# Strassen's seven products for the up projections of three SwiGLU parts

### Which function is being tuned?

```python
D_MODEL, SEQ, D_FF = 1024, 512, 2816

def _modulate(xn, shift, scale):
    return xn * (1.0 + scale) + shift

def _swiglu(x, w_in, w_out):
    a, b = jnp.split(x @ w_in, 2, axis=-1)
    return (jax.nn.silu(a) * b) @ w_out
```

### What does the change do?

Ten of the eleven pairs of hidden tiles in each of the three parts are computed by Strassen's scheme: the weights of a pair are taken as 2 x 2 blocks (even or odd input tiles, first or second output tile), the input as 2 x 2 blocks (even or odd tiles, first or second 256 tokens), and seven products of sums replace eight. The first pair stays plain. The sums of the input are made once for each part; those of the weights for each pair by VectorE, in the slab buffers and one further buffer Z. Each product is 4 blocks deep, 256 tokens wide, and is made for the gate and for the value. ScalarE copies four of the results of each out of PSUM (kept), VectorE adds them, and TensorE goes on adding in some of the banks. The second tile of a pair is finished within the program of the next pair (tail). The parts are cut in 12 and 10 tiles in place of 11 and 11.

The parts of the diff stand in this order: memory, TensorE (fast_pair), ScalarE (split, input_forms, fast_pair), VectorE (split, input_forms, fast_pair), SyncE.

```diff
+PARTS = ((0, 12), (12, 10))
+FAST = tuple(range(1, 11))
+FORMS = ("11", "12", "s2", "s1", "s3", "s4", "22")
...
+        if key in ("s01", "s10", "s11"):
+            return [(self.odd if i % 2 else self.even)[h][:, 256 * (i // 2):256 * (i // 2) + 256] for h in range(2) for i in range(8)]
...
+    def source(self, kind, r):
+
+        return self.Z if kind == "s1" else self.st[(r + {"12": 1, "s4": 1, "s3": 2, "22": 3}.get(kind, 0)) % NST]
...
+    def fast_pair(self, key, p, up):
+        m, w = self.m, self.w
+        g, n0, r0 = 2 * p, self.cur.at // 8, len(self.specs) // 8
+        for row, k in ((0, 0), (0, 1), (1, 0), (1, 1)):
+            self.specs += [(*up, c128((2 * i + k) * 128), c128(at + (g + row) * 128)) for at in (0, DFF) for i in range(4)]
+        self.plan += [(kind, r0) for kind in FORMS]
+        self.freed += [("sum", n0 + 5), ("lo", n0 + 5), ("lo", n0 + 4), ("lo", n0 + 6)]
+        self.cur.at += 56
+        ring = tuple(range(8))
+        def plain_form(k, h):
+            return [[t[2 * i + k][:, part(h)] for i in range(4)] for t in (m.HH, m.HL)]
+        def turned_form(t):
+            w.wait_ge("form lo", key, t)
+            return [[a[t][:, 256 * i:256 * i + 256] for i in range(4)] for a in (m.TH, m.TL)]
+        for step, kind in enumerate(FORMS):
+            n = n0 + step
+            w.wait_ge("lo", n)
+            s = n % NWS
+            hi, lo = plain_form(*{"11": (0, 0), "12": (1, 0), "s4": (1, 1)}[kind]) if kind in ("11", "12", "s4") else turned_form(("s1", "s2", "s3", "22").index(kind))
+            for x, name in enumerate(("gate", "val")):
+                bank = ("A", "B", "A", "E", "A", "E", "A")[step]
+                out = (key, name, bank, g)
+                if step in (0, 1, 3):
+                    b = self.bank(out, ring)
+                else:
+                    b = m.ps[self.banks[out]]
+                    w.wait_ge("kept", key, g, x, (None, None, 0, None, 1, 2, 3)[step])
+                for i in range(4):
+                    cols = slice(512 * x + 128 * i, 512 * x + 128 * i + 128)
+                    wh, wl = m.wh[s][:, cols], m.wl[s][:, cols]
+                    self.mm(b[:, 0:256], wh, hi[i], i == 0 and step in (0, 1, 3), False)
+                    self.mm(b[:, 0:256], wh, lo[i], False, False)
+                    self.mm(b[:, 0:256], wl, hi[i], False, i == 3, *([("q", key, g, x, step)] if i == 3 else []), *([("used", n)] if x and i == 3 else []))
...
-        if n < self.slabs:
-            self.w.wait_ge("slab", n)
+        if n < len(self.plan):
+            kind, r = self.plan[n]
+            if kind[0] == "s":
+                self.w.wait_ge("sum", n)
+            else:
+                self.w.wait_ge("slab", r + {"12": 1, "22": 3}.get(kind, 0))
             if n >= NWS:
                 self.w.wait_ge("used", n - NWS)
-            wh, st = (split_columns(a, n in self.narrow) for a in (self.m.wh[n % NWS], self.m.st[n % NST]))
+            wh, st = (split_columns(a, kind == "plain" and r in self.narrow) for a in (self.m.wh[n % NWS], self.m.source(kind, r)))
             self.act(wh, st, ACT.Copy, ("hi", n))
...
+    def input_forms(self, key):
+        for t in range(4):
+            self.w.wait_ge("form", key, t)
+            self.act(self.m.TH[t], self.m.TF[t], ACT.Copy, ("form hi", key, t), scale=-1.0 if t == 1 else 1.0)
+            yield
...
+    def fast_pair(self, key, p, j):
+        m, w, g = self.m, self.w, 2 * p
+        def keep(step, k, bank):
+            for x, name in enumerate(("gate", "val")):
+                w.wait_ge("q", key, g, x, step)
+                self.act(m.kept[x][k], self.ps(key, name, bank, g)[:, 0:256], ACT.Copy, ("kept", key, g, x, k))
+        for step in range(7):
+            finish(self.spend(8))
+            if step == 0:
+                self.finish_pair()
+            if step in (0, 2, 3, 4):
+                keep(step, {0: 0, 2: 1, 3: 2, 4: 3}[step], "E" if step == 3 else "A")
+        w.wait_ge("c1", key, g, 0)
+        self.act(m.c1[0], m.c1[0], ACT.Silu, (key, "silu", g))
+        w.wait_ge(key, "f", g)
+        self.half((key, "f", g), m.c1[0], m.AH[j])
+        def tail():
+            if g >= 2:
+                w.wait_ge("lo", key, "f", g - 1)
+            w.wait_ge("q", key, g, 0, 6)
+            self.act(m.y2[:, part(0)], self.ps(key, "gate", "A", g)[:, 0:256], ACT.Silu, ("free", (key, "gate", "A", g)), scale=-1.0)
+            w.wait_ge("c22", key, g, 0)
+            self.act(m.y2[:, part(1)], m.c22[0], ACT.Silu, (key, "silu", g + 1), scale=-1.0)
+            w.wait_ge(key, "f", g + 1)
+            self.half((key, "f", g + 1), m.y2, m.AH[j + 1])
+        self.tail = tail
...
             self.tt(wl, st, wh, SUB, ("lo", n))
+            s = [m.st[(r + k) % NST] for k in range(4)]
+            if kind == "11":
+                w.wait_ge("slab", r + 2)
+                w.wait_ge("slab", r + 3)
+                self.tt(m.Z, s[2], s[3], ADD, ("sum", n + 3))
+            if kind == "12":
+                w.own()
+                self.tt(s[2], s[2], s[0], ADD, ("sum", n + 3))
+                self.tt(s[0], s[0], m.Z, ADD, ("sum", n + 1))
+            if kind == "s2":
+                w.own()
+                self.tt(s[1], s[1], s[0], ADD, ("sum", n + 3))
...
+    def input_forms(self, key, l, sub):
...
+        def low(t):
+            w.wait_ge("form hi", key, t)
+            if t == 1:
+                self.stt(m.TL[t], T[t], -1.0, m.TH[t].bitcast(F32), MUL, SUB, ("form lo", key, t))
+            else:
+                self.tt(m.TL[t], T[t], m.TH[t].bitcast(F32), SUB, ("form lo", key, t))
+        pairs = m.mod[l][:, at:at + 8].rearrange("p (i k) -> p i k", k=2)
+        w.own()
+        self.tt(m.dsh, pairs[:, :, 1], pairs[:, :, 0], SUB)
+        self.tt(T[0], e0, e1, SUB, ("form", key, 0))
+        w.own()
+        cols = [slice(256 * i, 256 * i + 256) for i in range(4)]
+        for i, c in enumerate(cols):
+            self.stt(T[1][:, c], T[0][:, c], shift(i), o1[:, c], ADD, ADD, *([("form", key, 1)] if i == 3 else []))
+        yield
+        for i, c in enumerate(cols):
+            self.stt(T[2][:, c], o1[:, c], m.dsh[:, i:i + 1], e1[:, c], ADD, SUB, *([("form", key, 2)] if i == 3 else []))
+        w.own()
+        for i, c in enumerate(cols):
+            self.stt(T[3][:, c], T[1][:, c], shift(i), o0[:, c], SUB, SUB, *([("form", key, 3)] if i == 3 else []))
+        yield
+        for t in (1, 0, 2, 3):
+            if t == 1:
+                w.own()
+            low(t)
+            yield
...
+    def fast_pair(self, key, p, j):
+        m, w, g = self.m, self.w, 2 * p
+        def summed(out, kept, x, name, bank, step, *points):
+            w.wait_ge("kept", key, g, x, kept)
+            w.wait_ge("q", key, g, x, step)
+            self.tt(out, m.kept[x][kept], self.ps(key, name, bank, g)[:, 0:256], ADD, ("free", (key, name, bank, g)), *points)
+        for step in range(7):
+            finish(self.spend(8))
+            if step == 0:
+                self.finish_pair()
+            for x, name in enumerate(("gate", "val")):
+                if step == 1:
+                    summed(m.c1[x][:, part(0)], 0, x, name, "B", 1)
+                if step == 4:
+                    w.wait_ge("kept", key, g, x, 3)
+                    w.wait_ge("kept", key, g, x, 2)
+                    self.tt(m.c22[x], m.kept[x][3], m.kept[x][2], ADD, ("c22", key, g, x))
+                if step == 5:
+                    summed(m.c1[x][:, part(1)], 1, x, name, "E", 5, ("c1", key, g, x))
+        w.wait_ge(key, "silu", g)
+        w.own()
+        self.tt(m.c1[0], m.c1[0], m.c1[1], MUL, (key, "f", g))
+        self.rest((key, "f", g), m.c1[0], m.AH[j], m.AL[j])
+        def tail():
+            w.wait_ge(key, "silu", g + 1)
+            self.stt(m.y2[:, part(1)], m.c22[1], -1.0, m.y2[:, part(1)], MUL, MUL)
+            w.wait_ge("q", key, g, 1, 6)
+            self.stt(m.y2[:, part(0)], self.ps(key, "val", "A", g)[:, 0:256], -1.0, m.y2[:, part(0)], MUL, MUL, ("free", (key, "val", "A", g)), (key, "f", g + 1))
+            self.rest((key, "f", g + 1), m.y2, m.AH[j + 1], m.AL[j + 1])
+        self.tail = tail
...
-        for n in range(self.slabs):
+        for n in range(len(self.freed)):
             if n >= NST:
-                w.wait_ge("lo", n - NST)
+                w.wait_ge(*self.freed[n - NST])
             self.e.dma_start(m.st[n % NST], self.wst[n]).then_inc(*w.landed(f"slab_load{n % NST}", ("slab", n)))
```

More of the change, by code:

```diff
@@ L310, in __init__ @@
         self.f = [r(f"f{i}", 512) for i in range(3)]
+        self.TH, at = self.sb("TH", 4096, F32R, self.base), (self.base + 8 * t4, r.at[0])
+        self.TH = [self.TH[:, 1024 * k:1024 * k + 1024] for k in range(4)]
+        self.TF, self.TL = ([a[:, 1024 * k:1024 * k + 1024] for a in (self.sb(f"{n}{i}", 2048, dt, at[i]) for i in range(2)) for k in range(2)]
+                            for n, dt in (("TF", F32), ("TL", F32R)))
+        r.at[0] += 4 * t4
```

(175 more changed lines are left out.)

### What does the profiler show before the change?

How to read it: one execution, slowest core, us unless ns; L and a number is a source line. 1 busy time by engine, 2 the same in 40 slices (tenths; PEclk the granted TensorE clock), 3 DMA queues, 4 the chain that set the end, 5 groups by cost and what they waited for, 6 DMA issues and landing times.

```text
span 3326.3 us, 47255 instructions
## 1 busy us (share of the span) xinstructions
PE 3285.8 (99%) x20115; PEld 2688.0 (81%) x20115; DVE 1819.3 (55%) x3063; ACT 1290.9 (39%) x2160; POOL 118.7 (4%) x211
## 2 busy tenths in 40 slices
PE   8999999999999999999999999999999999999998
PEld 6878767888888888887778888888888877788887
DVE  6575764678666655665655533353334565553333
ACT  5233565335344422334543322242223455342222
POOL 1000000101000011100000000000000000000000
PEclk9999999999999999999999999999999999999999
DMA  4011103655544365643112222322323321223222
GB/s 157 22 58 31 39 27 107 222 177 196 183 146 137 131 226 202 241 140 100 47 55 95 96 95 95 101 90 96 101 96 109 105 76 45 83 89 101 95 97 69
DMA packets 101730, 364.10 MB, mean 109 GB/s; under 512 B 11776, under 2 KB 13888, under 8 KB 100880
## 3 DMA queue, kind: packets, MB, share of 16 engines
q1 hardware_dynamic: 77040, 272.14, 24.5%
q0 software_dynamic: 24480, 88.95, 8.1%
HBM read 358.94 MB, written 2.10 MB: 109 GB/s over the span
## 4 chain that ended last, share of the span: by engine, by line
PE 93%; DVE 4%; ACT 2%; issue 0%; DMA 0%; POOL 0%; DVEq 0%; ACTq 0%; POOLq 0%
PE ps_run L459 91%; PE ps_run L849 1%; DVE wl L2054 1%; ACT nrm L1267 1%; DVE nrm L2061 0%; ACT wh L1267 0%; PE ps_run L1118 0%; ACT HH L1267 0%; DVE HL L2061 0%; DVE msk L2058 0%; ACT bias L1267 0%; DVE X L2061 0%; DMA vec<-vec 0%; DVE L L2270 0%; DVE HL L2054 0%
## 5 line engine op out<-in xcount | busy, mean ns | idle before, releaser
L459 PE MATMUL ps_run<-HH,wh 128*128 128x512 f32 (+1 forms) x2776 | 1063.3, 383 | 10.0 <-DVE nrm L2061 3.0
L459 PE MATMUL ps_run<-HH,wl 128*128 128x512 f32 (+1 forms) x2776 | 1045.7, 377 | 0.0
L459 PE MATMUL ps_run<-HL,wh 128*128 128x512 f32 (+1 forms) x2776 | 1043.8, 376 | 0.5 <-DVE HL L2054 0.5
L2054 DVE TENSOR_TENSOR wl<-st,wh 128x1024 fp32r<-128x1024 f32 (+1 forms) x511 | 622.2, 1218 | 710.9 <-ACT wh L1267 710.9
L1267 ACT ACTIVATE wh<-st 128x1024 fp32r<-128x1024 f32 (+1 forms) x511 | 534.7, 1048 | 712.9 <-PE ps_run L459 711.2
L459 PEld LDWEIGHTS ps_run<-HH,wh 128*128 128x128 f32 x2776 | 522.5, 188 | 113.9 <-DVE HL L2061 4.5
L459 PEld LDWEIGHTS ps_run<-HL,wh 128*128 128x128 f32 x2776 | 522.7, 188 | 96.8 <-issue 3.8
L459 PEld LDWEIGHTS ps_run<-HH,wl 128*128 128x128 f32 x2776 | 522.3, 188 | 96.4
L459 PE MATMUL ps_run<-AH,wh 128*128 128x512 f32 (+1 forms) x1167 | 446.5, 383 | 0.0
L459 PE MATMUL ps_run<-AH,wl 128*128 128x512 f32 (+1 forms) x1167 | 440.8, 378 | 0.0
L459 PE MATMUL ps_run<-AL,wh 128*128 128x512 f32 (+1 forms) x1167 | 440.6, 378 | 0.0
(11 more groups left out here) (426 smaller groups left out, 3320.2 us busy)
## 6 DMA issues: line engine op xcount, KB each, us to landing
st<-wst SPq DMA_DIRECT2D x511, 512.0 KB, 3.3
mb<-ada POOLq DMA_DIRECT2D x144, 512.0 KB, 4.6
cw<-cw POOLq DMA_DIRECT2D x4, 1024.0 KB, 6.3
X<-xT SPq DMA_DIRECT2D x8, 256.0 KB, 5.8
X<-xT POOLq DMA_DIRECT2D x8, 256.0 KB, 4.1
out<-X SPq DMA_DIRECT2D x16, 128.0 KB, 1.8
kc<-kc POOLq DMA_DIRECT2D x1, 1073.5 KB, 7.0
mb<-cond POOLq DMA_DIRECT2D x2, 512.0 KB, 6.7
```

Source lines behind the costliest of these rows:

```text
L459: i = self.e.matmul(out, lhsT, rhs, start=start, stop=stop, skip_group_check=True)
L2054: self.e.tensor_tensor(out, a, b, op).then_inc(*self.w.done(*points))
```

### How long did it take before?

| | before |
|---|---|
| median of 3 runs | 3326.79 us (3325.61 to 3328.11) |
| span of the profiled execution | 3326.3 us |
| TensorE (PE) busy | 3285.8 us, 99% |
| weight loads (PEld) busy | 2688.0 us, 81% |
| VectorE (DVE) busy | 1819.3 us, 55% |
| ScalarE (ACT) busy | 1290.9 us, 39% |
| chain that ended last | PE 93%, DVE 4%, ACT 2% |

### Did it help?

The edit cost 2.4% of the run time.

| | before | after |
|---|---|---|
| median | 3326.2 us (4 runs) | 3406.36 us (4 runs, 3402.84 to 3411.06) |
| ratio after to before | | 1.0241, 95% interval 1.0227 to 1.0256 |
| span of the profiled execution | 3326.3 us | 3409.1 us |
| TensorE (PE) busy | 3285.8 us, 99% | 3264.5 us, 96% |
| VectorE (DVE) busy | 1819.3 us, 55% | 2161.5 us, 63% |

What follows compares the result with a forecast made beforehand. The prediction took TensorE to set the pace where the change acts. Borders 110, hand-overs 14 and starts 18, less 51 us gained, made 91 us more than before (3326.2 us measured): 3418 us, range 3350 to 3465 us.

Steps and rivals of the forecast that it cites:

- TensorE sets the pace before the change, 21.7 us a plain pair: Where the change acts, TensorE is busy 40.00 of 40 us; a plain pair's 96 matmuls at 0.226 us take 21.7 us.
- 168 matmuls at 0.119 us, 20.0 us a pair, 51 us won in 30 pairs: In each seven-product pair, 168 matmuls of 256 columns take 20.0 us, 1.7 us less in each of 30 pairs.
- VectorE has 19.0 us of work in a pair of 20.0 us and hands over to ScalarE in between: In each seven-product pair, VectorE's splits, sums and shorter operations take 19.0 us, with waits for ScalarE (1.05 and 0.63 us).
- A border costs 4.6 us, and 0.6 us for hand-overs: 124 us at 24: At 8 inner borders in each of three parts, TensorE waits 4.6 us, 110 us, plus some 14 us for hand-overs.
- The starts of the parts cost 18 us, by the input sums: In each part's first pair, VectorE's 11.6 us of input sums and low halves cost 6 us, 18 us over three parts.
- The strongest way to the other side: At borders, three weight buffers hide VectorE's lateness, stalls under 0.5 us each, kernel at 3290 us; chance of faster 0.15.

### Why was the prediction right, and where its terms were off?

The forecast was slower, 3418 us in a range of 3350 to 3465 us; the kernel takes 3406.4 us. The direction and the main mechanism came out, but the gain and the cost of the borders were both taken too large, the cost of the starts was near in size on the wrong ground, and the cost of the clock was missing.

The main cause of the outcome: at each of 24 borders between seven-product pairs TensorE waits, some 3.4 us each, for a chain through VectorE and ScalarE that ends the pair before, and in which the sums of weights stand. With those four sums cut from 1024 to 16 columns, and the rest of the work, its order and the banks left, the waits at the borders vanished and the kernel took 3315.9 us, 90 us less. With all the work left, but the end of a pair two products later and the PSUM banks so given out that the second product never gets one of the pair before, it took 3357.8 us, and 3342.2 us with the first sum later too. The other banks alone made it 3433.4 us, an end one product later alone 3455.3 us. So neither the ring of banks nor the amount of VectorE's work is the cause by itself; it is where that work stands in the way of what TensorE needs next.

- *TensorE sets the pace before the change, 21.7 us a plain pair.* Right: five plain pairs took 108.6 us with no wait.
- *168 matmuls at 0.119 us, 20.0 us a pair, 51 us won in 30 pairs.* Too large. Five pairs without any wait, in the kernel with the short sums, took 102.0 us, 20.4 us each, so 30 x 1.3 = 39 us. The distance of matmuls is 0.120 us, which makes 20.2 us, and the rest lies at the starts of the products; I had taken the mean of thirteen in one run. The Trainium skill, TensorE: Matmul & The Clock Gate, section Back-to-back issue gap, gives N/2.4 + 2.5 ns for isolated matmuls, which makes 109 ns for 256 columns, an estimate, and adds that in a stream of weight loads and matmuls both set the distance. The trace does not come down to that estimate: it has 120 ns.
- *VectorE has 19.0 us of work in a pair of 20.0 us and hands over to ScalarE in between.* Right in kind, a little large in size: in one pair of the last part (3255.74 to 3279.68 us) VectorE was busy for 17.9 us. TensorE waited for banks that the two of them give back late. VectorE has 12% of the chain that ended last, where it had 4%.
- *A border costs 4.6 us, and 0.6 us for hand-overs: 124 us at 24.* The step that was mis-sized most. In the last part five pairs at full clock took 115.7 us against 102.0 us without waits: 13.7 us over four borders, 3.4 us each, 82 us in all. From the end of the sixth product (1971.7 us, 48 matmuls before the first gap) to the free value bank (1982.6 us) it is 10.9 us, where I had 11.7 us before the hand-overs. I had laid instruction after instruction end to end; in the trace the next one often starts 0.09 us before the one before it ends (a sum from 1974.63 us, 1.23 us long, and the next at 1975.77 us), and this can outweigh the hand-overs, though no run parts the two.
- *The starts of the parts cost 18 us, by the input sums.* About the right size, on the wrong ground. With the input sums but no fast pair the kernel was only 4.8 us slower than before. What is left of the 80 us after the other terms is 23 us. Some 5 us of them are those 4.8 us, and the other 18 us come with the first fast pair of each part: there TensorE waited 21.5 us in sum, of it 11.1 us in one piece in the first part, for a bank of the last plain tile, whose product stood behind sums of weights and the input's low halves on VectorE. With the short sums these three waits were still 16.2 us.
- *Not in the sum at all: the clock.* 44.4 us of the changed kernel behind the first 1800 us were at half clock (1.2 in place of 2.4 GHz), none in the kernel before (the last 6 us of both, at half clock in each trace, are left out); by the distances of the matmuls in them this cost 14 us. There were 7 such stretches, each of which began in a wait of TensorE or within 1.4 us behind one. Three of them stood at borders, the others where a part starts or at the down projection. With the other banks alone there were 26, where 24 borders and 3 starts have a wait. The Trainium skill, TensorE: Matmul & The Clock Gate, section HAM oscillation — how this bites in real kernels, describes a kernel whose TensorE waits for data between short pieces of work and starts each piece at the lower clock. The traces agree in kind: that of the kernel with other banks alone at nearly every wait, that of the changed kernel at 3 of its 24 borders.

-39 + 82 + 23 + 14 = 80 us, in which the 23 us are what the others leave. The missing 14 us of the clock, the 12 us by which the gain was smaller, and 5 us more at the starts made up for most of the 42 us by which the borders were over-sized. That the value was met within 12 us is in part such luck.

The strongest way to the other side was that three weight buffers hide VectorE's lateness and the kernel ends at 3290 us. They did not: the wait at a border, 2.1 and then 1.2 us, was for banks, and with the banks out of the way 3.1 us for ScalarE's copy of the first product.

### What carries over to other kernels?

Where TensorE is the bound, fewer columns only pay if the engines that feed and empty it keep their distance in each short stretch: here 7/8 of the columns was 6% less time for a pair without waits (20.4 against 21.7 us, with most of the sums of weights left out), and 0.8% with all of the work in the best order tried (21.55 us), and it took more than twice the VectorE time in the half that was compared (84.5 against 37.7 us). Before giving an engine more work, follow its program across the border of one unit of work and note every thing that the bound engine needs from it there (banks, copies, operands, buffers to load into); removing the wait that shows only brings up the next one, in this kernel banks, then a copy, then weight halves and a transfer. Look at how long each single wait of TensorE is, too: in these kernels one of 3.1 us brought a stretch at half clock at nearly every border, and two of 2.1 and 1.2 us at 3 of 24.

### What did the runs show of the hardware?

- The kernel with other banks alone waited no longer in sum than the changed one (3.1 us in one piece at a border, against 2.1 and 1.2 us with 1.4 us of matmuls between), and yet lost 36 us more to the half clock (50 against 14 us in the whole kernel): in the second half of s11 the granted clock was 0.92 against 1.00. With the end of a pair one product later and the banks left, where the waits at a border are up to 3.7 us, it was 0.91.
- Matmuls of 256 columns with a weight load each, of 191 to 192 ns, started every 120 ns; those of 512 columns, with loads of 188 ns, every 226 ns. So by their records the loads of the shorter matmuls overlap one another, and they did not keep the shorter matmuls from coming almost twice as often.
